# Attention scores of a hybrid layer as two passes of 128 rows over rounded high and low parts

### What does this kernel compute?

```python
def _fox_attention(q, k, v, cq, ck):
    ...
        s = jnp.einsum('bqhd,bkhd->bhqk', qb, k).astype(jnp.float32)
        s = s + jnp.swapaxes(cqb, 1, 2)[..., None] - ckh[:, :, None, :]
        s = jnp.where(kpos[None, :] <= qpos[:, None], s, -jnp.inf)
        p = jax.nn.softmax(s, axis=-1)
        return jnp.einsum('bhqk,bkhd->bqhd', p.astype(v.dtype), v)
...
    fq = _rms(fs(c_q), pr['fox_q_norm']) * (FOX_HEAD_DIM ** -0.5)
    fk = _rms(fs(c_k), pr['fox_k_norm'])
```

### What does the change do?

Queries and keys are each split into a part rounded to the short format (high) and the rest (low). For each head, one key tile of 128 rows holds the high part on the head's own 64 rows and the low part on the other 64. A first query tile holds the high part on both halves; a second holds the low part on both. The score product becomes two passes of all 128 rows, in rounded float32. ScalarE makes the rounded copies, VectorE the differences; the cached keys are split in the same way. The key tiles lie on the partitions' space that the projected queries and keys of the unit occupied. The sample's output goes straight to its output tile in place of a copy that was kept until the end of the unit.

```diff
-                q = fx_q[pb:pb + 64, t_0:t_0 + m_]
                 mm(bank[0:m_, 0:keys], cum_t[0:104, q0:q0 + m_], fx_ch[hh][0:104, k0:k0 + keys], True, False)
-                if tb < 4:
-                    mm(bank[0:m_, 0:keys], q, fx_k[pb:pb + 64, 0:keys], False, False)
-                else:
-                    mm(bank[0:m_, 0:PAST], q, fx_kc[pb:pb + 64, :], False, False)
-                    mm(bank[0:m_, PAST:keys], q, fx_k[pb:pb + 64, t_0:t_0 + m_], False, False)
+                k1 = fx_k1[(FOX_FIRST + n) % 2, hh]
+                for q in (fx_q1[hh], fx_q2[hh]):
+                    if tb < 4:
+                        mm(bank[0:m_, 0:keys], q[:, t_0:t_0 + m_], k1[:, 0:keys], False, False)
+                    else:
+                        mm(bank[0:m_, 0:PAST], q[:, t_0:t_0 + m_], fx_kc1[hh], False, False)
+                        mm(bank[0:m_, PAST:keys], q[:, t_0:t_0 + m_], k1[:, t_0:t_0 + m_], False, False)
...
-                    pe.wait_ge(S["fx_tok"], 3 * n + 3)
-                    pe.wait_ge(S["fx_bias"], 2 * n + 2)
+                    pe.wait_ge(S["fx_tok"], 2 * n + 2)
+                    pe.wait_ge(S["fx_lo_bias"], 5 * n + 5)
                     fox_scores(n, 0)
...
+                    act.wait_ge(S["fx_qkd"], 2 * n + 2)
+                    for hh, (rows, other) in enumerate(HEAD_ROWS):
+                        fn(fx_q1[hh][rows, :], fx_q[rows, :], ACT.Copy)
+                        fn(fx_q1[hh][other, :], fx_q[rows, :], ACT.Copy)
+                        own.tell(fn(fx_k1[u % 2, hh][rows, 0:TOK], fx_k[rows, :], ACT.Copy), "fx_rstd_hi")
                 elif s == 2:
...
-                    own.tell(fn(fx_kc, pair[2][:, 640:768], ACT.Copy), "fx_tok")
+                    for hh, (rows, _) in enumerate(HEAD_ROWS):
+                        ins = fn(fx_kc1[hh][rows, :], pair[2][rows, 640:768], ACT.Copy)
+                    own.tell(ins, "fx_rstd_hi")
...
+                    dve.wait_ge(S["fx_rstd_hi"], 5 * n + 4)
+                    for hh in (1, 0):
+                        rows, other = HEAD_ROWS[hh]
+                        k1 = fx_k1[u % 2, hh]
+                        own.step(tt(fx_q2[hh][other, :], fx_q[rows, :], fx_q1[hh][rows, :].bitcast(F32), ALU.subtract))
+                        own.step(tt(fx_q2[hh][rows, :], fx_q[rows, :], fx_q1[hh][rows, :].bitcast(F32), ALU.subtract))
+                        own.tell(tt(k1[other, 0:TOK], fx_k[rows, :], k1[rows, 0:TOK].bitcast(F32), ALU.subtract), "fx_lo_bias")
...
+                    dve.wait_ge(S["fx_rstd_hi"], 5 * n + 5)
+                    for hh, (rows, other) in enumerate(HEAD_ROWS):
+                        last = tt(fx_kc1[hh][other, :], pair[2][rows, 640:768], fx_kc1[hh][rows, :].bitcast(F32), ALU.subtract)
+                    own.tell(last, "fx_lo_bias")
...
-                            own.tell(V.tensor_copy(fx_os, pair[3][:, 0:NS_TOK]), "fx_osd")
+                            j = 8 + n
+                            dve.wait_ge(S["y_stored"], 16 * (j - 1))
+                            own.tell(tt(y_out[j % 2][:, 512:TOK], pair[3][:, 0:NS_TOK], part[u % 2, 3][:, 512:TOK], ALU.mult), "fx_osd")
```

More of the change, by code:

```diff
@@ L248 @@
 FOX_ITEMS = [(_hh, 4) for _hh in range(2)] + [(_hh, _tb) for _tb in range(4) for _hh in range(2)]
+HEAD_ROWS = ((slice(0, 64), slice(64, P)), (slice(64, P), slice(0, 64)))
+FOX_FIRST = UNITS.index(("fox", 0))
 FOX_STEPS = {s: (2 * s - 8, 2 * s - 7) for s in range(4, 9)}
@@ L329, in hybrid_layer @@
             cache_v = arena("cache_v", [P, GW])
+            fx_k1 = {}
             for par in range(2):
                 for k in range(2):
+                    with nc.sbuf_tensor(f"fx_k1_{par}{k}", [P, PAD + 1], F32R) as fx_k1[par, k]:
+                        pass
                     part[par, k] = arena(f"part{par}{k}", [P, PAD + 1])
@@ L345, in hybrid_layer @@
                 pass
-            with nc.sbuf_tensor("fox_scratch", [P, 5824], F32), nc.sbuf_tensor("fx_ch", [P, 2, 704], F32R) as fx_chs:
+            with (nc.sbuf_tensor("fox_scratch", [P, 5632], F32), nc.sbuf_tensor("fx_ch", [P, 2, 704], F32R) as fx_chs,
+                  nc.sbuf_tensor("fx_kc1", [P, 2, P], F32R) as fx_kc1s, nc.sbuf_tensor("fx_q2_1", [P, TOK], F32R) as fx_q2_1):
                 fx_ch = [fx_chs[:, i, :] for i in range(2)]
+                fx_kc1 = [fx_kc1s[:, i, :] for i in range(2)]
+            with nc.sbuf_tensor("fx_q1", [P, 2, TOK], F32R) as fx_q1s, nc.sbuf_tensor("fx_q2_0", [P, TOK], F32R) as fx_q2_0:
+                fx_q1 = [fx_q1s[:, i, :] for i in range(2)]
+                fx_q2 = [fx_q2_0, fx_q2_1]
         y32 = at(0, "y32", [P, KT, TOK])
@@ L464, in hybrid_layer @@
         fx_kt, fx_v = cut(4 * TOK, 5, P), cut(4 * TOK + 640, 5, P)
[L465 to L468, removed]
+        fx_ex = [cut(4 * TOK + 1280 + i * 512, 512) for i in range(2)]
+        fx_pt = [cut(4 * TOK + 2304 + i * 512, 512) for i in range(2)]
         lr_tiles = [[cut((6 * par + i) * CONV, CONV) for i in range(6)] for par in range(2)]
@@ L506, in hybrid_layer @@
         hg_state hg_o hg_sqd hg_stat hg_rstd hg_out
-        fx_sqd fx_stat fx_rstd fx_qkd fx_tr fx_tok fx_bias fx_score fx_neg fx_expd fx_pd fx_t fx_ptd fx_pv fx_osd fx_kout fx_vout
+        fx_sqd fx_stat fx_rstd_hi fx_qkd fx_tr fx_tok fx_lo_bias fx_score fx_neg fx_expd fx_pd fx_t fx_ptd fx_pv fx_osd fx_kout fx_vout
         lr_conv lr_gates lr_act lr_m2 lr_sqrt oc_ready oc_psum oc_copied oc_stored
@@ L1459, in fox @@
                     for out in (fx_sqq, fx_sqk):
-                        own.tell(fn(out, out, ACT.Exp, scale=-0.5), "fx_rstd")
+                        own.tell(fn(out, out, ACT.Exp, scale=-0.5), "fx_rstd_hi")
+                    act.wait_ge(S["fx_qkd"], 2 * n + 2)
[3 more added lines that the diff above has]
+                        own.tell(fn(fx_k1[u % 2, hh][rows, 0:TOK], fx_k[rows, :], ACT.Copy), "fx_rstd_hi")
                 elif s == 2:
@@ L2084, in fox @@
                                                         (fx_k, pcol[:, R_KN:R_KN + 1], fx_sqk))):
-                        dve.wait_ge(S["fx_rstd"], 2 * n + w + 1)
+                        dve.wait_ge(S["fx_rstd_hi"], 5 * n + w + 1)
                         own.tell(stt(dst, part[u % 2, w][:, 0:TOK], gain, r, ALU.mult, ALU.mult), "fx_qkd")
+                    dve.wait_ge(S["fx_rstd_hi"], 5 * n + 4)
[5 more added lines that the diff above has]
+                        own.tell(tt(k1[other, 0:TOK], fx_k[rows, :], k1[rows, 0:TOK].bitcast(F32), ALU.subtract), "fx_lo_bias")
                 elif s == 2:
@@ L2090, in fox @@
                         h = 2 * n + hh
-                        own.tell(ts(fx_ch[hh][0:104, :], cum_s[0:104, :].bitcast(F32), sel_fox[0:104, h:h + 1]), "fx_bias")
+                        own.tell(ts(fx_ch[hh][0:104, :], cum_s[0:104, :].bitcast(F32), sel_fox[0:104, h:h + 1]), "fx_lo_bias")
+                    dve.wait_ge(S["fx_rstd_hi"], 5 * n + 5)
+                    for hh, (rows, other) in enumerate(HEAD_ROWS):
+                        last = tt(fx_kc1[hh][other, :], pair[2][rows, 640:768], fx_kc1[hh][rows, :].bitcast(F32), ALU.subtract)
+                    own.tell(last, "fx_lo_bias")
                 elif s == 3:
@@ L2107, in fox @@
                     j = 8 + n
[L2108 to L2111, removed]
+                    own.mark(tt(y_out[j % 2][:, 0:512], pair[3][:, 0:512], part[u % 2, 3][:, 0:512], ALU.mult), "y_done")
             def lru(n, s, u):
```

### What did one profiled run look like?

How to read it: one execution, slowest core, us unless ns; L and a number is a source line. 1 busy time by engine, 2 the same in 40 slices (tenths; PEclk the granted TensorE clock), 3 DMA queues, 4 the chain that set the end, 5 groups by cost and what they waited for, 6 DMA issues and landing times.

```text
span 2674.2 us, 45547 instructions
## 1 busy us (share of the span) xinstructions
PE 2615.7 (98%) x19267; PEld 2556.7 (96%) x19267; DVE 1692.8 (63%) x2318; ACT 1104.1 (41%) x1526; POOL 361.6 (14%) x167
## 2 busy tenths in 40 slices
PE   8999999999999999989999999999999999999998
PEld 8999999998888999989999999999999999999998
DVE  5846444422212753397777777777777766888787
ACT  5334544443334722254443434444444344333334
POOL 3443322222222433300000000000000000000000
PEclk9999999999999999999999999999999999999999
DMA  7323222222223363225454544444444474656543
GB/s 230 99 68 96 74 71 71 71 79 67 62 61 101 98 189 115 75 68 157 126 157 126 153 130 148 135 143 140 141 142 142 133 284 157 224 195 218 174 160 116
DMA packets 418500, 347.42 MB, mean 130 GB/s; under 512 B 15560, under 2 KB 395700, under 8 KB 417724
## 3 DMA queue, kind: packets, MB, share of 16 engines
q1 hardware_dynamic: 400500, 328.83, 40.8%
q10 hardware_dynamic: 17800, 15.69, 1.9%
HBM read 277.90 MB, written 66.60 MB: 129 GB/s over the span
## 4 chain that ended last, share of the span: by engine, by line
PE 53%; DVE 2%; DMA 1%; issue 1%; ACT 0%; SPq 0%; ACTq 0%; DVEq 0%
PE pair L764 52%; DMA f_raw<-in_w_down_dram 1%; DVE xq L1726 1%; DVE f_lo L1718 0%; PE pair L1159 0%; DVE gx_hi L1718 0%; DVE s_buf L1718 0%; DVE gx_lo L1718 0%; DVE gx_th L1718 0%; DVE glu_t L1718 0%; DVE acc L1718 0%; DVE gx_tl L1718 0%; ACT L1177 0%; DVE glu_lo L1718 0%; ACT f_hi L1177 0%
## 5 line engine op out<-in xcount | busy, mean ns | idle before, releaser
L764 PE MATMUL pair<-gx_lo,f_hi 128*128 128x288 f32 x2520 | 542.6, 297 | 6.2 <-DVE pre L1718 5.7
L764 PE MATMUL pair<-gx_hi,f_hi 128*128 128x288 f32 x2424 | 521.9, 296 | 3.0 <-DVE f_lo L1718 2.0
L1177 ACT ACTIVATE f_hi<-f_raw 128x1024 fp32r<-128x1024 f32 (+4 forms) x328 | 292.8, 894 | 527.0 <-PE pair L764 522.8
L764 PE MATMUL pair<-h_hi,w_hi 128*128 128x288 f32 x2208 | 488.6, 301 | 5.9 <-DVE h_lo L1718 3.5
L764 PE MATMUL pair<-h_lo,w_hi 128*128 128x288 f32 x2208 | 478.2, 296 | 0.0
L764 PE MATMUL pair<-h_hi,w_lo 128*128 128x288 f32 x2208 | 478.2, 296 | 0.0
L716 POOL TENSOR_TENSOR w_lo<-raw,w_hi 128x1024 fp32r<-128x1024 f32 x138 | 343.3, 2491 | 759.6 <-ACT w_hi L1177 759.0
L764 PEld LDWEIGHTS pair<-gx_lo,f_hi 128*128 128x128 f32 x2520 | 415.6, 188 | 6.8 <-DVE pre L1718 6.0
L764 PE MATMUL pair<-gx_lo,f_lo 128*128 128x288 f32 x1424 | 419.9, 295 | 0.0
L764 PEld LDWEIGHTS pair<-gx_hi,f_hi 128*128 128x128 f32 x2424 | 399.4, 188 | 3.7 <-DVE f_lo L1718 2.5
L764 PE MATMUL pair<-dx_hi,f_hi 128*128 128x288 f32 x1232 | 367.6, 298 | 10.5 <-DVE f_lo L1718 5.2
(11 more groups left out here) (228 smaller groups left out, 2967.0 us busy)
## 6 DMA issues: line engine op xcount, KB each, us to landing
raw<-in_w_in_dram SPq DMA_DIRECT2D x52, 1024.0 KB, 5.6
f_raw<-in_w_gate_dram SPq DMA_DIRECT2D x44, 1024.0 KB, 5.8
f_raw<-in_w_up_dram SPq DMA_DIRECT2D x44, 1024.0 KB, 9.7
glu_spill<-glu_hi SPq DMA_DIRECT2D x22, 1008.0 KB, 3.8
glu_spill<-glu_lo SPq DMA_DIRECT2D x22, 1008.0 KB, 3.8
dx_hi<-glu_spill SPq DMA_DIRECT2D x22, 1008.0 KB, 6.8
dx_lo<-glu_spill SPq DMA_DIRECT2D x22, 1008.0 KB, 8.9
f_raw<-in_w_down_dram SPq DMA_DIRECT2D x28, 640.0 KB, 6.4
```

The lines of the kernel that those rows point to most:

```text
L764: return nc.tensor.matmul(out, lhsT, rhs, start=start, stop=stop, **kw)
L1177: return nc.scalar.activation(out, in_, f, **kw)
```

### How fast was the old version?

| | |
|---|---|
| time, median of 3 runs | 2675.07 us (2672.2 to 2675.67) |
| span of the profiled execution | 2674.2 us |
| TensorE busy, whole span | 2615.7 us (98%) |
| VectorE, ScalarE, GpSimd busy, whole span | 1692.8, 1104.1, 361.6 us |
| TensorE busy from 575 to 870 us, the FoX stretch | 290.05 of 295 us |
| VectorE, ScalarE, GpSimd busy in that stretch | 65.72, 116.86, 70.58 us |
| TensorE waiting for another engine in that stretch | 4.9 us, all on ScalarE, longest 1.5 us |
| mean granted TensorE clock | 0.994 of full speed, 1.00 in that stretch |

### Faster or slower?

Change in run time: +0.62%.

The changed kernel takes 2691.8 us (median of 4 runs, 2691.72 to 2692.05) against 2675.37 us before on the same chip (4 runs, 2672.2 to 2675.97): a ratio of 1.0062, with a 95% interval of 1.0048 to 1.0076. It is slower by 16.4 us. The span of the profiled execution is 2689.7 us, 15.5 us more than before.

A forecast was written before the change was run, and what follows sets the result against it. The prediction took TensorE to bound the kernel where the change acts. Prompt products saving 12.8 us plus sample items 1 us, less 2 us of waiting, came close to 12 us: 2663 us, range 2656 to 2670 us.

The forecast's parts named there:

- That TensorE bounds this stretch: Between 575 and 870 us TensorE is busy 290.05 of 295 us; time taken off its queue moves the end almost equally.
- That the products save 13.8 us: Score products on TensorE: two rounded-float32 passes save 12.8 us over 32 prompt items, perhaps 1 us over eight sample items.
- a gain that the prediction named and put at nothing: Format change before and after the score product, visible in the 0.35 us cumulative pass, may shrink; nothing counted for it.
- That the stages lie one projection half of about 13 us apart: In the first three units, stages about 13 us apart hide the copies and subtractions added on ScalarE and VectorE.
- That the last unit waits some 2 us more: In the last unit stages are packed more closely; TensorE may wait some 2 us more for the split.
- That a wait costs its own length and no more: TensorE's wait for the split enters the sum as 2 us, with no further term for it.
- That 4 us of copies and 3.4 us of subtractions are added: Per unit, ScalarE gets six copies of 0.68 us, about 4 us; VectorE six subtractions of about 0.57 us, 3.4 us.
- the prediction's chain of 7.5 us: The whole chain of copies and subtractions on ScalarE and VectorE, put at 7.5 us in each of four units.
- The way to the other side: TensorE waits out the whole chain in four units: 30 us added against 14 saved, 2691 us; slower given 0.04.

### Why was the prediction wrong?

The main cause of the 16.4 us: making the split took longer than TensorE needed to reach the scores, so it stood still once in each of the four FoX units, 26.6 us in all where it had been 1.5, and ran at half its clock for some 5 to 7 us after each wait. With the gate products made earlier and the subtractions begun after three of the six copies, and the score products untouched, the waits fell to 7.0 us and the kernel took 2664.56 us, 12.2 us less than before the change. The two-pass products are not to blame: in that kernel they ran at the full clock in the three units with at most 0.59 us of wait, and with the prompt items' products alone put back to float32, the waits kept, the kernel took 2710.21 us, slower still.

The account, up to the first gate product of the RG-LRU units, which came at 864.2 us before and at 879.1 after, 14.9 us later: the waits at the first score item grew from 1.5 to 26.6 us, 25.1 more. The low clock costs 2.0, 3.0 and 2.1 us in the first three units (the distance to the next unit's scores, less the wait that ends it, against the same distance in the kernel whose chain was rearranged, where the clock stays high; for example 80.70 - 5.46 - 72.26 = 2.98). For the last unit no such pair of distances exists: about 3 us are what remains there if the products save 5.0 us in it too. That is 10 us in all. The products give back 5.0 us in each unit, 20 us. The sum is 15.1. The rest of the 16.4 us, 1 to 2 us, was not traced; it is also all that is left for the other parts of the change, such as the sample's output that goes straight to its tile.

- That TensorE bounds this stretch, so that its time moves the end: right. The prompt products alone moved the time by 17.9 us when they were put back to float32.
- That the products save 13.8 us (12.8 for the prompt, 1 for the sample): right in its mechanism, too small. They save 20 us. Only the product was counted; the passes beside it, also in rounded float32, became cheaper too once no float32 product stood between them (0.19 of the 0.67 us of the item with 384 keys), a gain that the prediction named and put at nothing. The sample's items saved about 0.25 us each, 2 us in all.
- That the stages lie one projection half of about 13 us apart and hide the added work in the first three units: this is the step that failed. A line of the merged timeline that ends in x2 holds two matmuls, so a pass of 288 columns costs 0.13 us, and a half of 8 k-tiles, three passes and two token halves is 48 passes, 6.4 us. The rate per column was right; the length of a half came out twice too long. From the sums of the norms (571.7 us) to the scores TensorE needs 16.1 us, two such halves and some products, and the chain to the last split tile ran until 593.7, 22 us. What was free is seen in the trace of before: VectorE was done with the last thing that the scores needed of it 5.7 us before TensorE came to them (6.2 in the second and third unit). The change made the chain 11.6 us longer, and TensorE waited for the difference, 6.0 us in the first unit and 5.5 in the next two.
- That the last unit waits some 2 us more: it waited 8.2 us more (9.69 against 1.51). There nothing was free: before, VectorE ended the gate products at 813.32 and TensorE came to the scores at 813.34.
- That a wait costs its own length and no more, which is how the sum treats it: the half clock after the waits added about 10 us, and the prediction has no term for it.
- That 4 us of copies and 3.4 us of subtractions are added: the copies took 4.2 us, the subtractions 6.8 us in the first unit. A subtraction over 64 rows takes 0.75 us, not 0.57, and one of six took 2.85 us there (2.78 in the last unit), beside a GpSimd operation on a projection weight. The 3.17 us of gate products behind them were in the chain before the change as well (3.27 us); they belong in the chain that is held against TensorE's time, and the prediction's chain of 7.5 us leaves them out. About 2.1 of the 3.17 us fell beside a GpSimd operation too: the same two products took 1.08 us in the last unit, where GpSimd was not running.
- The way to the other side, 2691 us if TensorE waits out the whole chain: the time came out so (2691.8) by chance. It put 30 us of waits against 14 us of saving; the runs show 25 us of waits and 10 us of low clock against 20 us of saving. A slower kernel was given a chance of 4%, because the slack was believed.

It is chance, too, that the rearranged kernel comes close to the 2663 us forecast: it saves 20 us, where 13.8 were counted, and gives 5.5 us back in waits and about 3 in low clock, where 2 were counted.

The page "TensorE: Matmul & The Clock Gate" of the Trainium skill (Part 1: The HAM clock gate) says that the array falls back to half its clock when it stands idle, that activity gives it the full clock again, and that the kernels measured there showed these two levels and none between. The trace agrees: 0.50 and 1.00, with mean values between them only in stretches that hold a change of level.

### What carries over to other kernels?

Before work is moved from the bounding engine to others, measure the time from its inputs to the first use of its result on the bounding engine, starts against starts, and lay the whole serial chain of the helpers beside it, including operations that already stand behind the new ones. Here 16.1 us stood against 22. Where the chain is too long, first look for operations in it that do not depend on it (the gate products) and for waits on all of a batch where a part would do (three of six copies): together they took the kernel from 2691.8 to 2664.56 us, some 27 us, and took no work away. And put a price on what follows a wait: here the half clock after the waits cost 10 us on top of 25.

### What did the runs show of the hardware that was not expected?

- Short waits already cost clock: with the gate products made earlier, TensorE waited 2.06 us in the third unit and was at 0.50 a microsecond after it had resumed, for about 3 us. The waits of 2.59, 2.07 and 2.06 us in its first three units cost 1.4 us of low clock each, by the distances to the next unit's scores. With both rearrangements it waited 0.59 us in the first unit and stayed at 1.00, as it did after the wait of 1.51 us in the kernel before.
- A subtraction or a pair of gate products on VectorE took three to four times as long where it met a GpSimd operation. GpSimd's timeline after, in the first unit:

```profile
584.21 2.68 POOL L724 TENSOR_TENSOR w_lo<-raw,w_hi 128x1024 fp32r<-128x1024 f32 x1 [9.28 <-ACT w_hi L1186]
590.06 2.62 POOL L724 TENSOR_TENSOR w_lo<-raw,w_hi 128x1024 fp32r<-128x1024 f32 x1 [3.17 <-ACT w_hi L1186]
```

The subtraction that began at 584.66 took 2.85 us instead of 0.75, and the gate products from 589.89 took 3.17 instead of 1.08. The "GPSIMD Engine Reference" of the Trainium skill (Specifications) says that GpSimd's interfaces to SBUF are shared with VectorE, with contention for VectorE's instructions of two SBUF inputs or in a two-port mode. The row of the subtraction, which has two SBUF inputs, agrees; the gate products have one tensor input, and no trace shows the mode in which they ran. Both ended shortly after GpSimd's operation did (587.51 against 586.89, and 593.06 against 592.68), and the pair of subtractions that was already under way when GpSimd began, at 584.21, took its usual 1.54 us. That looks like the later operation standing until the earlier is through, and not like two that share; no run varied it.

- Between products in rounded float32, a float32 product of 64 rows cost more than its own time: with two passes of 128 rows in rounded float32 in its place, the pass before it took 0.09 us less and the one behind 0.10 us less, in the item with 384 keys. Whether the format or the number of rows does this, no run separates.
